# Feature-by-token queries and paired heads in the attention stage of a hybrid retention and sparse-attention layer

**Trace summary.** How to read it: one execution, slowest core, us unless ns; L and a number is a source line. 1 busy time by engine, 2 the same in 40 slices (tenths; PEclk the granted TensorE clock), 3 DMA queues, 4 the chain that set the end, 5 groups by cost and what they waited for, 6 DMA issues and landing times.

```text
span 1495.7 us, 23331 instructions
## 1 busy us (share of the span) xinstructions
PE 1437.8 (96%) x7796; PEld 1185.9 (79%) x7796; DVE 1013.6 (68%) x1903; ACT 752.0 (50%) x1549; POOL 799.7 (53%) x681
## 2 busy tenths in 40 slices
PE   6998899999999899999999999999999999999996
PEld 6986687878777678878878888888887888888875
DVE  5368577777786665523568656656669777777789
ACT  5467477777676788723353343433443322332333
POOL 2310456666551353013455545645658978877887
PEclk9999899999999899999999999999999999999998
DMA  7210312121208352124322343343365444444344
GB/s 231 75 37 22 102 36 67 38 55 52 53 24 171 94 149 69 44 92 156 127 71 103 146 151 126 138 166 111 137 219 219 166 141 146 158 144 144 101 178 169
DMA packets 124030, 172.99 MB, mean 116 GB/s; under 512 B 46440, under 2 KB 96008, under 8 KB 121736
## 3 DMA queue, kind: packets, MB, share of 16 engines
q1 hardware_dynamic: 119984, 140.02, 30.3%
q10 hardware_dynamic: 3928, 31.48, 5.1%
HBM read 119.59 MB, written 51.88 MB: 115 GB/s over the span
## 4 chain that ended last, share of the span: by engine, by line
PE 61%; DVE 4%; issue 2%; ACT 2%; SPq 1%; POOL 1%; DMA 0%; DVEq 0%; ACTq 0%; POOLq 0%
PE wide L389 10%; PE wide L390 10%; PE wide L391 10%; PE paired L389 7%; PE paired L390 7%; PE paired L391 7%; PE wide L1979 2%; PE paired L2008 2%; PE paired L1990 2%; DVE t_first_T L2994 0%; PE paired L2304 0%; DVE ob_mT_lo L2392 0%; DVE qT L1857 0%; PE paired L1965 0%; ACT ob_mT_hi L2322 0%
## 5 line engine op out<-in xcount | busy, mean ns | idle before, releaser
L2201 POOL TENSOR_TENSOR wu_lo<-raw_u,wu_hi 128x512 fp32r<-128x512 f32 x64 | 96.9, 1527 | 148.2 <-ACT wu_hi L2196 148.1
L389 PE MATMUL paired<-w_hi,aT_hi 128*128 128x512 f32 x320 | 132.7, 415 | 1.4 <-PEq L424 1.4
L391 PE MATMUL paired<-w_hi,aT_lo 128*128 128x512 f32 x320 | 127.0, 397 | 0.0
L390 PE MATMUL paired<-w_lo,aT_hi 128*128 128x512 f32 x320 | 126.6, 396 | 0.0
L374 POOL TENSOR_TENSOR w_lo<-stage,w_hi 128x512 fp32r<-128x512 f32 (+1 forms) x50 | 64.4, 1302 | 100.4 <-ACT w_hi L369 100.4
L3125 DVE TENSOR_TENSOR acc<-wide,acc 128x512 f32<-128x512 f32 x116 | 79.4, 687 | 45.4 <-PE wide L391 45.2
L1070 ACT ACTIVATE spare<-scores,sl_key 128x768 bf16<-128x768 f32 (+2 forms) x96 | 100.0, 1042 | 10.8 <-DVE sl_key L1176 3.8
L389 PE MATMUL paired<-aT_hi,wu_hi 128*128 128x512 f32 x240 | 95.1, 396 | 2.8 <-DVE f_out L2690 1.6
L2201 POOL TENSOR_TENSOR wu_lo<-w_sum,wu_hi 128x512 fp32r<-128x512 f32 x60 | 96.5, 1640 | 0.0
L390 PE MATMUL paired<-aT_lo,wu_hi 128*128 128x512 f32 x240 | 93.6, 390 | 0.0
L391 PE MATMUL paired<-aT_hi,wu_lo 128*128 128x512 f32 x240 | 93.5, 390 | 0.0
(11 more groups left out here) (399 smaller groups left out, 4687.0 us busy)
## 6 DMA issues: line engine op xcount, KB each, us to landing
f_scratch<-f_out ACTq DMA_DIRECT2D x15, 1984.0 KB, 6.1
w_all<-f_scratch SPq DMA_DIRECT2D x32, 896.0 KB, 4.8
raw_u<-in_w_up SPq DMA_DIRECT2D x16, 1024.0 KB, 5.3
raw_d<-in_w_down SPq DMA_DIRECT2D x16, 1024.0 KB, 6.8
stage<-in_w_in SPq DMA_DIRECT2D x32, 256.0 KB, 3.4
stage<-mix_scratch SPq DMA_DIRECT2D x9, 512.0 KB, 4.1
h_scratch<-ob_h SPq DMA_DIRECT2D x9, 512.0 KB, 2.9
fn_h<-h_scratch SPq DMA_DIRECT2D x9, 512.0 KB, 7.7
```

The source lines that it names most:

```text
L389: nc.tensor.matmul(out, lhs[0], rhs[0], start=first, stop=False, skip_group_check=onto)
L390: nc.tensor.matmul(out, lhs[0], rhs[1], start=False, stop=False, skip_group_check=onto)
L391: return nc.tensor.matmul(out, lhs[1], rhs[0], start=False, stop=last, skip_group_check=onto)
L2201: self.nc.gpsimd.tensor_tensor(self.room.wu[1][:, s], self.source(i), self.room.wu[0][:, s].bitcast(F32), ALU.subtract).then_inc(self.lo_d ...
```

**Timings so far.**

| What | us |
|---|---|
| Median of three runs (lowest 1496.91) | 1498.56 |
| The profiled execution's own time | 1497.54 |
| Its span in the profile | 1495.7 |
| TensorE busy, share of the span | 1437.8, 96% |
| VectorE busy | 1013.6, 68% |
| ScalarE busy | 752.0, 50% |
| GpSimd busy | 799.7, 53% |
| First and last product of logits in attention (L1979), start | 490.9 and 635.8 |

**Reference program.**

```python
a = rms_norm(x, g_pre_mix); proj = a @ w_in            # ... aq, ak, av are columns of proj
qg = q.reshape(B, Tq, KV, R, HD)
logits = jnp.einsum('bqgrd,bqkgd->bqgrk', qg, k_sel) * (HD ** -0.5)
logits = jnp.where(valid, logits + bias, -jnp.inf)     # bias by distance, from rel_bias
p = jax.nn.softmax(logits, axis=-1)
out = jnp.einsum('bqgrk,bqkgd->bqgrd', p, v_sel)
mix = jnp.concatenate([o_ret, o_att], axis=-1) @ w_out
```

**Change tried.** The query projection of the prompt now puts weights on the stationary side and 512 tokens on the moving side, so its result is features by tokens; VectorE makes the low part, both parts go to a scratch tensor, and attention reads them back as they are needed. The indexer block keeps the turned keys, high and low. Logits of two heads (one of each key head) are made together: three products of 64 rows each, one head in the upper rows, the other in the lower rows. In the first four tiles the pairs alternate between the halves of both PSUM buffers. From tile 4 on both buffers are full and a pair waits for VectorE's reading of the pair before; in the last three tiles VectorE reads the far keys of both heads first, and the first 512 columns of the next pair wait for that alone.

```diff
 # index block: keys kept as they are turned
+                key_rows = akT[:] if t == PT else kT[0][:, t * P:(t + 1) * P]
+                nc.scalar.activation(key_rows, tq[t % 2][:, 0:P], ACT.Copy)
...
+                if t < PT:
+                    nc.vector.tensor_tensor(kT[1][:, k], tq[t % 2][:, 0:P], kT[0][:, k].bitcast(F32), ALU.subtract)
...
 # retention: the query projection
+        def lower_queries(k):
+            r = NR + 1 + k
+            dve.wait_ge(evac, r + 1)
+            if k >= 3:
+                dve.wait_ge(*stored(k - 3))
+            nc.vector.scalar_tensor_tensor(q_low[:, k % 3], pj[r % 2][:], -1.0, qkvg[:, r % 4, :],
+                                           ALU.mult, ALU.subtract).then_inc(aq_low, 1)
...
+            if i >= NR + 3:
+                pe.wait_ge(aq_low, i - NR - 2)
...
+                if i > NR:
+                    group, m = feature_block(i - NR - 1)
+                    f, tokens = slice(m * P, (m + 1) * P), slice(512 * group, 512 * (group + 1))
+                    mm = three_products(nc, pj[i % 2][:], [w[:, g % RING, f] for w in (ring.hi, ring.lo)],
+                                        [x[:, c, tokens] for x in aT], c == 0, c == DC - 1)
...
 # attention: queries come in ready
-        sp.dma_start(qrow[:, n % 2], repeated(q, 2, 2)).then_inc(q_in[n % 2], 16)
-        sp.dma_start(krow[:, n % 2], repeated(k, 2, 2)).then_inc(q_in[n % 2], 16)
+        sp.dma_start(qT[:, t % 2].bitcast(F32), q_d[t]).then_inc(q_in[t % 2], 16)
...
+    FIRST_FAR, SPLIT = 2 * HEADS, 5 * HEADS
+    def logits_of(u):
+
+        first = 512 * (u // 2 % 2) if u < PT // 2 * HEADS else 0
+        return wide[u % 2][:, first:]
...
 # VectorE
         for u in range(END):
-            for n in queries_at(u):
-                lower_queries(n)
+            if u < NU and (u < SPLIT or u % 2 == 0):
+                logits_far(u)
+            if SPLIT <= u < NU and u % 2 == 0:
+                logits_far(u + 1)
             if u < NU:
-                logits(u)
+                logits_near(u)
...
 # TensorE
-                mm.then_inc(q_turned, 1)
...
-        def qk_u(u):
-            t, h = head(u)
-            if u >= 2:
-                pe.wait_ge(lg_done, u - 1)
-            L = P * (t + 1)
-            pe.wait_ge(q_lo, 3 * (t + 1))
-            g, m = h // 4, h % 4
+        def qk_pair(u):
+
+            t, m = u // HEADS, u % HEADS // 2
+            L = P * (t + 1)
+            free = u - 2 if t < PT // 2 else u
+            if u % HEADS == 0:
+                pe.wait_ge(q_in[t % 2], 16 * (t // 2 + 1))
+            early = u > SPLIT
+            if early:
+                pe.wait_ge(far_done, u - FIRST_FAR)
+            elif free > 0:
+                pe.wait_ge(lg_done, free)
             for c0 in range(0, L, 512):
+                if early and c0:
+                    pe.wait_ge(lg_done, free)
                 w = min(512, L - c0)
-                for k in range(2):
-                    mm = nc.tensor.matmul(qk[u % 2][:, c0:c0 + w], qT[:, (t + 1) % 2, KV * m + g],
-                                          kT[k][:, g, c0:c0 + w], start=(k == 0), stop=(k == 1))
-            mm.then_inc(qk_done, 1)
+                for i, (q, k) in enumerate(((0, 0), (0, 1), (1, 0))):
+                    for g in range(KV):
+                        r = slice(HD * g, HD * (g + 1))
+                        mm = nc.tensor.matmul(logits_of(u + g)[:, c0:c0 + w], qT[r, t % 2, q, m], kT[k][r, c0:c0 + w],
+                                              start=(i == 0), stop=(i == 2))
+                        if i == 2 and c0 + w == L:
+                            mm.then_inc(qk_done, 1)
...
         for u in range(END):
-            for n in queries_at(u):
-                queries_turn(n)
-            if u < NU:
-                qk_u(u)
+            if u == 0:
+                sample_queries_turn()
+            if u < NU and u % 2 == 0:
+                qk_pair(u)
```

More of the change, by code:

```diff
@@ L174, in hybrid_layer_kernel @@
         phase_a = top.enter_context(ExitStack())
+        kT = [nc.alloc_sbuf_tensor_at(f"kT_{n}", [P, SEQ], F32R, offset=213952 + 4096 * i)
+              for i, n in enumerate(("hi", "lo"))]
+        q_low = nc.alloc_sbuf_tensor_at("q_low", [P, 3, 512], F32R, offset=222144)
         first_key = lambda t: P * t * (t + 1) // 2
@@ L191, in hybrid_layer_kernel @@
         sem_scope.append(ExitStack())
-        index_block(nc, a, x_p, x_s, rows, sem, ident, a_tile, ring, akT, xs, score, iw_d, toep_d,
+        index_block(nc, a, x_p, x_s, rows, sem, ident, a_tile, ring, akT, kT, xs, score, iw_d, toep_d,
                     (ck_pf, cv_pf, ci_pf, ck_sf, cv_sf, ci_sf))
@@ L204, in hybrid_layer_kernel @@
             with ExitStack() as ctx:
-                retention, mask_out = retention_programs(nc, ctx, wide, narrow, a, sem, ident, a_tile, ring, score,
-                                                         spare, mix, aq_d, st_p, st_s)
+                retention, mask_out, store_queries = retention_programs(
+                    nc, ctx, wide, narrow, a, sem, ident, a_tile, under, ring, score, spare, mix, aq_d, q_d, q_low, st_p, st_s)
             ring_scope.close()
[L208 to L212, removed]
             index_scope.close()
@@ L216, in hybrid_layer_kernel @@
                 del sems[n]
+            with ExitStack() as ctx:
+                attention = attention_programs(
+                    nc, ctx, wide, narrow, a, sem, ident, ring, mask_out, store_queries, aq_d, q_d, akT, kT, score, toep_d,
+                    spare, bias_s, mix, cv_pf, cv_s, w_out, under, stage)
+            phase_a.close()
             room = Room(nc, stage, under)
@@ L401, in split_points, with index_block @@
     return plan
-def index_block(nc, a, x_p, x_s, rows, sem, ident, a_tile, ring, akT, x, score, iw_d, toep_d, caches):
+def index_block(nc, a, x_p, x_s, rows, sem, ident, a_tile, ring, akT, kT, x, score, iw_d, toep_d, caches):
     ck_pf, cv_pf, ci_pf, ck_sf, cv_sf, ci_sf = caches
@@ L895, in _, with retention_programs @@
             past_sum(STREAMS - 1)
[L898 removed]
+def retention_programs(nc, ctx, wide, narrow, a, sem, ident, a_tile, aT, ring, score, spare, mix, aq_d, q_d, q_low, st_p,
+                       st_s):
     NR = PAIRS * TILES
@@ L945, in retention_programs @@
     aq_out = [sem(f"rt_aq_out{i}") for i in range(4)]
+    aq_low = sem("rt_aq_low")
+    stored = lambda k: (aq_out[k % 4], 32 * (k // 4 + 1) + 16 * (k % 4 == 3))
     st_out, s1_out = sem("rt_st_out"), sem("rt_s1_out")
@@ L953, in retention_programs @@
     unit = lambda r: (r // TILES, r % TILES) if r < NR else (PAIRS, Q_ORDER[(r - NR) % TILES])
+    feature_block = lambda k: (k // 4, k % 4)
     def store_queries(sp, j):
-        t = Q_ORDER[j]
         sp.wait_ge(evac, NR + j + 1)
-        sp.dma_start(aq_d[t * P:(t + 1) * P], qkvg[:, (NR + j) % 4, :]).then_inc(aq_out[j % 4], 16)
+        high = qkvg[:, (NR + j) % 4, :]
+        if j == 0:
+            sp.dma_start(aq_d, high).then_inc(aq_out[3], 16)
+            return
+        k = j - 1
+        group, m = feature_block(k)
+        for part, src in enumerate((high, q_low[:, k % 3].bitcast(F32))):
+            if part == 1:
+                sp.wait_ge(aq_low, k + 1)
+            sp.dma_start(q_d[4 * group:4 * group + 4, :, part, m].rearrange("t p n -> p t n"),
+                         src.rearrange("p (t n) -> p t n", t=4)).then_inc(aq_out[k % 4], 16)
     def sync_first(sp):
@@ L1003, in sync @@
     def sync(sp):
-        for j in range(3, TILES):
-            store_queries(sp, j)
         sp.wait_ge(og_out[0], 16 * (NR // 2))
@@ L1017, in evacuate @@
                 act.wait_ge(sg_done, r - 3)
[L1018 to L1022, removed]
+            elif r == NR + 4:
+                act.wait_ge(aq_out[3], 16)
+            elif r > NR + 4:
+                act.wait_ge(*stored(r - NR - 5))
             if r >= NR:
+                cells = qkvg[:, r % 4, :] if r == NR else qkvg[:, r % 4, :].bitcast(F32R)
+                nc.scalar.activation(cells, pj[r % 2][:], ACT.Copy, scale=-1.0).then_inc(evac, 1)
                 return
+            nc.scalar.activation(qkvg[:, r % 4, :], pj[r % 2][:], ACT.Copy).then_inc(evac, 1)
             act.wait_ge(evac, r + 1)
@@ L1369, in vector @@
                 settle_rank(i - RANK_FROM - 1)
+            if i >= NR + 2:
+                lower_queries(i - NR - 2)
             if 1 <= i <= NR:
@@ L1413, in vector @@
         settle_rank(RANK_STEPS - 1)
+        lower_queries(PT - 1)
     def tensor(pe):
@@ L1485, in tensor @@
                     ring.wait_lo(pe, g)
-                mm = three_products(nc, pj[i % 2][:], [a_tile(n, t)[:, c] for n in range(2)],
-                                    [ring.hi[:, g % RING, :], ring.lo[:, g % RING, :]],
-                                    c == 0, c == DC - 1)
+                if i > NR:
[3 more added lines that the diff above has]
+                                        [x[:, c, tokens] for x in aT], c == 0, c == DC - 1)
```

(121 more changed lines are left out.)

54 lines of the change are left out of this document (10 added, 44 removed).

**Effect.** Faster: a run takes 0.58% less time than it did.

The changed kernel took 1488.78 us, the median of four runs (1487.70 to 1490.26); the kernel before took 1497.74 us beside it. The ratio is 0.9942, 95% interval 0.9924 to 0.9959: 9 us faster, clear of noise and well within 2%. The profiled execution took 1490.26 us, its span is 1488.2 us.

What follows compares the result with a forecast made beforehand. TensorE was taken to bound attention, until ScalarE does: transposes about 10 us, logits 8 and the starting wait 2 to 3 make 20 to 21 us, less 5 given back, about 15. Predicted 1483 us, range 1476 to 1493.

Steps and rivals of the forecast that it cites:

- Transposes: Attention on TensorE: turning queries and keys goes, 8 tiles of 10 transposes at 0.13 us each, about 10 us less.
- Logits: Attention on TensorE: three products for two heads instead of four, 33 us to 25, 8 less, if row halves run at once.
- The forecast's own size for the old logits: Attention before the change: all 64 units have 73,728 columns, 33 us at 0.23 us per 512-key product.
- strongest way to a slower kernel: Attention logits: row halves run one after the other, logits 50 us, pairs waiting on VectorE show 5 more: 1508 us.
- The start of attention: Start of attention: the 1.91 us wait for the lowered keys goes, 2 to 3 us with what precedes it.
- What is given back: Tile 4, without the early start, and middle tiles, where ScalarE nears its limit: 5 us taken back, shared buffers included.
- the sum of the gains: Attention: transposes, logits and the wait at the start together save 20 to 21 us, before 5 us given back.
- full clock: Attention between 600 and 640 us: TensorE busy 39.96 of 40 us at full clock, so it bounds the stage.

**Why the prediction was right, and where its sum was off.**

The main cause of the measured 9 us: TensorE sets the pace of the attention stage, and the change takes 20 us of transposes and logits and 2 us of idle time from it. Of these, 13.7 us come back in TensorE's other work. Of what was lost, about 6 us are half clock in the first three tiles (6.3 us less with TensorE's idle time there filled); 5.8 us stand in the turns' share even at full clock, most of it stops where the array changes its shape (0.14 to 0.16 us a change, two further changes a pair). A tile here is 128 queries, the stage has eight, and a pair is two heads of one tile.

**Transposes, predicted 10 us.** Right: from start to start the turning of queries and keys took 10.4 us before and 0.5 after.

**Logits, predicted 8 us, if both row halves run at once.** Right in mechanism and near in size: the logits' share of TensorE's time, from start to start, went from 44.3 us to 34.3, and to 32.4 where the clock was kept full. The forecast's own size for the old logits, 33 us from their columns alone, was low by 11 us, and the gain came out larger than 8 in spite of the new stops. That the overlap is the cause is shown: with both heads forced into the same 64 rows, everything else kept, the logits took 62.7 us and the kernel 1515.38 us against 1488.78, slower than the kernel before. This was also the forecast's strongest way to a slower kernel, put at 1508 us. The Trainium skill, TensorEngine Tiling (Array Packing), § Key Properties, says that different tiles of the array can load weights and multiply in parallel; the starts in twos, 0.23 us apart, agree.

**The start of attention, predicted 2 to 3 us.** About right: VectorE's first reading of logits began at 489.1 us and not at 491.7, and the stage's recorded idle time fell by 2.3 us (9.5 to 7.2).

**What is given back, predicted 5 us, for shared buffers and for ScalarE near its limit.** This is the step that failed: the sum of the gains, 20 to 21 us, stood (22 us by the rows), and the term for losses was too small and named the wrong causes. It measured 11 to 12 us by the forecast's own sum (20 to 21 less 9), 13.7 by the rows. The shared buffers cost nothing that shows: without the early start of the next pair the kernel took 1488.66 us against 1488.78. TensorE's recorded waits for ScalarE rose from 2.7 to 4.2 us, half of the latter in tiles 0 to 2. What took the gain instead:

- The clock. The forecast read "full clock" from a late window of the kernel before and carried it to the whole stage. In the changed kernel's trace the granted clock is 0.50 for 23.9 us of tiles 0 to 2, after stretches in which TensorE was busy 0.93 and 1.70 of 2.5 us; before it was 10.3 us. With 15 thrown-away products in that idle time the clock stays at 1.00 and the kernel takes 1482.49 us, 6.3 us less. Without any such product in tile 2, three runs in which the clock happened to stay at 1.00 in tile 2 show that tile at 15.7 us, against 18.7 with 6.8 us of half clock. The kernel before, filled in the same way, gained 0.8 us with an interval that holds no change at all (0.9976 to 1.0003). So most of the 6 us are a loss that the change brought. What makes the clock fall is not isolated: behind the same idle time in tile 2 it fell in two traces and not in three others.
- The shape of the array. Logits of 64 rows stand between turns of 128 rows, so a pair now has four changes of shape where it had two. A thrown-away product of another shape put between the halves of 16 pairs cost 5.1 us more than the same columns in the neighbours' shape (1495.39 against 1490.25 us), 0.16 us a change by these medians and 0.14 by the trace. At that price 64 further changes would be 9 to 10 us. The places themselves show 0.27 us a pair, 8.6 us for 32 pairs: 0.17 from a turn to the logits, which stand in the turns' rows (43.8 us of turns at full clock against 38.0 before), and 0.10 from the logits to a turn, inside the logits' own time. These distances were read in the late tiles; for the small early ones they are carried over, not shown. The Trainium skill, TensorEngine Tiling (Array Packing), § Key Properties, says that changing the tiling mode drains TensorE; the 0.14 to 0.16 us agree and give it a size.

Point estimate 1483, measured 1488.78: direction and range right, size too hopeful by 6 us. That the kernel with its idle time filled lands on the estimate is partly luck: the logits gave more than the forecast's 8 us, and the changes of shape took 6 to 9 us that it did not have.

**What to carry to other kernels.**

Work taken from the pacing engine is worth less than its own time if what is left becomes thinner or changes form more often: add up what goes, and then look at how often the array changes between shapes, at 0.14 to 0.16 us each here, and at the granted clock of every part of the stage, not of its busiest part. A short tile that leaves TensorE idle can cost more afterwards than during the wait: 4.2 us of thrown-away products, most of them in such idle time, gave 6 us back here. Before two half-array products are counted as one, look in the timeline for a place where such products already run, and see whether they start together.

**What was not expected of the hardware.**

- The order in the queue did not matter to the overlap: with all three products of one row half issued before the three of the other, they still started in twos 0.23 us apart, and the kernel took 1488.25 us. Each row half went on with its own products.
- The price of half clock differed by far: taking 6.9 of 10.3 us of it away gave the kernel before 0.8 us (its interval holds no change), while taking 23.9 us away gave the changed kernel 6.3 us, with thrown-away products added in both; in tile 2 alone 6.8 us of it cost 3.0 us. Why is not shown.
- The fall of the clock was not the same in every execution: of five traces with the same idle time in tile 2 (waits of 0.7 and 0.8 us), two have 6.8 us at half clock there and three have none.
